# A down slab's first subtraction, the last broadcast and the buffers of cached keys and values in an eight-core decoder layer

### What is the reference?

```python
def layer(...):
    xn = rmsnorm(x, norm_mix_g)
    u, v, bg, cg, xin, ga, gb = jnp.split(xn @ w_in, IN_SPLITS, axis=-1)
    v = layernorm(v, ln_v_g, ln_v_b)
    y_a = chunk_spatial_gate(u, v, w_spatial, b_spatial)
    conv, conv_state = causal_dwconv(cg * xin, conv_prev, conv_w)
    y_b = bg * conv
    merged = jax.nn.sigmoid(ga) * (y_a @ w_branch_a) + jax.nn.sigmoid(gb) * (y_b @ w_branch_b)
    h = x + merged @ w_mix_out
    h = h + cross_attn(rmsnorm(h, norm_x_g), k_mem, v_mem, w_q, w_x_out)
    h = h + jnp.square(jax.nn.relu(rmsnorm(h, norm_mlp_g) @ w_up)) @ w_down
    return h, v, conv_state

def cross_attn(hn, k, v, w_q, w_xo):
    q = (hn @ w_q).reshape(n, t, X_HEADS, X_HEAD_DIM)
    s = jnp.einsum("bthd,bmhd->bhtm", q, k) * (X_HEAD_DIM ** -0.5)
    p = jax.nn.softmax(s, axis=-1)
    o = jnp.einsum("bhtm,bmhd->bthd", p, v).reshape(n, t, D_MODEL)
    return o @ w_xo

# reference(): the layer runs on the prompts (memory keys and values from mem_prompt @ w_k, w_v)
# and on the samples (cached keys and values, 256 tokens a sample, 4 heads of 512), then
y_prompt = rmsnorm(hp, norm_final_g)
y_sample = rmsnorm(hs, norm_final_g)
```

### What does the change do?

Three parts. The list of VectorE puts `d2` of each group's first down slab before the last column's activation sums, and `d5` of it before `w3` and `w4`; products 7 and 6 wait for `w3` and `w4` by name. The last diagonal, broadcast and first scaling are cut into thirds of the tokens (`dgt`, `rbf`, `yt`). The key and value buffers go from 7 to 11: a new tile KX holds four, whose first loads are issued after `GB, 15` where the others' come after `mix, 0`, and the scratch for the descriptors of software DMA is set to 8192 bytes.

```diff
@@ -25,7 +25,7 @@
 OFF_U, OFF_V, OFF_B, OFF_C, OFF_XIN, OFF_GA, OFF_GB = 0, 1024, 2048, 3072, 4096, 5120, 7168
 SCALE = 512 ** -0.5
 NB = 3
-NKV = 7
+NKV = 11
 SLAB = 4096
 BLK = 1024
 TH = TO // 2
@@ -112,7 +112,7 @@
                 if i == 6 and fg == 3 and m:
                     o.append(("st3", m - 1))
                 o.append(("dm", fg, m, i))
-    o += [("st3", 7), ("rbf",)]
+    o += [("st3", 7)] + [("rbf", t) for t in range(NT)]
     return o
 
 
@@ -224,15 +224,18 @@
             if c:
                 o += [(n, fg, c - 1) for n in ("h1", "h2", "h3", "h4")]
             o.append(("ur", fg, 2 * c + 1))
+        o.append(("d2", fg, 0))
         o += [(n, fg, 7) for n in ("h1", "h2", "h3", "h4")]
         for m in range(8):
-            o += [(n, fg, m) for n in ("w3", "w4", "d2", "d5", "d1", "d4", "d3")]
+            o += [(n, fg, m) for n in (("w3", "w4", "d2", "d5") if m else ("d5", "w3", "w4"))]
+            o += [(n, fg, m) for n in ("d1", "d4", "d3")]
             if m < 7:
                 o += [("wp", fg, m + 1), ("w1", fg, m + 1)]
             o += [("d7", fg, m), ("d6", fg, m)]
             if fg == 3 and m:
                 o.append(("ss", m - 1))
-    o += [("ss", 7), ("rc", 3), ("dg", 3)] + [("y", k) for k in range(KC)]
+    o += [("ss", 7), ("rc", 3)] + [("dgt", t) for t in range(NT)] + [("yt", t) for t in range(NT)]
+    o += [("y", k) for k in range(1, KC)]
     return o
 
 
@@ -300,7 +303,7 @@
 
 
 def build_program():
-    nc = bass.Bass("TRN2", target_bir_lowering=False)
+    nc = bass.Bass("TRN2", target_bir_lowering=False, dynamic_dma_scratch_size=8192)
 
     def din(name, shape):
         return nc.dram_tensor(name, list(shape), F32, kind="ExternalInput").ap()
@@ -429,8 +432,10 @@
         WsT = CA[:, 512:1024].bitcast(BF16).rearrange("p (a g t) -> p a g t", a=2, g=4)
         sconvT = CA[:, 1024:1280].rearrange("p (c n) -> p c n", c=8)
         pss = CA[:, 1280:1536].rearrange("p (c b k) -> p c b k", c=8, b=16)
+        KX = sb("KX", [P, 2048])
         kvr = [t[:, c:c + 512].bitcast(BF16) for t, c in (
-            (rbc, 0), (rbc, 512), (CA, 0), (CA, 512), (CA, 1024), (S, 1156), (S, 1668))]
+            (KX, 0), (KX, 512), (KX, 1024), (KX, 1536), (rbc, 0), (rbc, 512), (CA, 0), (CA, 512), (CA, 1024), (S, 1156),
+            (S, 1668))]
         sts = UW[:, 7940:8196]
         rbm = sts[:, :]
         pns = sb("pns", [P, 256], BF16)
@@ -538,7 +543,7 @@
             for k in range(8, KC):
                 e.dma_start(out=R[:, k, :], in_=xT[k, :, 0:TO]).then_inc(xr_in[k], 16)
             for k in range(KC):
-                e.wait_ge(dve_op, DVE["y", k])
+                e.wait_ge(dve_op, DVE["y", k] if k else DVE["yt", NT - 1])
                 e.dma_start(out=y_o[k, :, :], in_=R[:, k, :]).then_inc(y_out, 16)
             e.wait_ge(y_out, 16 * KC)
             e.wait_ge(conv_out, 32)
@@ -561,7 +566,7 @@
                 need = PE[slabs[slab_before(i)][3]] if i >= NB else 0
                 loads.append((need, i, "w", i))
             for i, u in enumerate(kv_units):
-                need = PE[kv_units[i - NKV]] if i >= NKV else PE["mix", 0]
+                need = PE[kv_units[i - NKV]] if i >= NKV else PE["GB", 15] if i < 4 else PE["mix", 0]
                 loads.append((need, PE[u], u[0], i))
             for need, _, what, i in sorted(loads, key=lambda x: (x[0], x[2] != "w", x[1])):
                 if need:
@@ -575,7 +580,7 @@
                 else:
                     _, h, b = kv_units[i]
                     src = ck if what == "k" else cv
-                    if i == 0:
+                    if i == 4:
                         e.wait_ge(conv_out, 32)
                     e.dma_start(out=kvr[i % NKV], in_=src[h, b, :, :]).then_inc(kv_in[i % NKV], 16)
 
@@ -930,9 +935,11 @@
                         rhs = [M[:, c, TH:TO] for c in range(8)]
                     elif i == 7:
                         e.wait_ge(dve_op, DVE["d1", fg, m])
+                        e.wait_ge(dve_op, DVE["w3", fg, m])
                         wt, out, first = raw[:, 16:24, :], pair["a"], False
                         rhs = [HS[:, c, 1, :] for c in range(8)]
                     else:
+                        e.wait_ge(dve_op, DVE["w4", fg, m])
                         if m:
                             e.wait_ge(dve_op, DVE["d6", fg, m - 1])
                         else:
@@ -963,12 +970,11 @@
                                           start=(k == 2 * m and t == 0), stop=(k == 2 * m + 1), skip_group_check=True)
                     mm.then_inc(pe_unit, 1)
                 elif kind == "rbf":
-                    a = acc[0]
-                    e.wait_ge(dve_op, DVE["dg", 3])
-                    for t in range(NT):
-                        m = e.matmul(a[:, t, 0:NW], lhsT=ones_f[:, :],
-                                     rhs=dgz[:, 3 * t:3 * t + 3, :].rearrange("p i t -> p (i t)"), start=True, stop=True)
-                    m.then_inc(pe_unit, 1)
+                    t = u[1]
+                    e.wait_ge(dve_op, DVE["dgt", t])
+                    e.matmul(acc[0][:, t, 0:NW], lhsT=ones_f[:, :],
+                             rhs=dgz[:, 3 * t:3 * t + 3, :].rearrange("p i t -> p (i t)"), start=True,
+                             stop=True).then_inc(pe_unit, 1)
 
         @block.scalar
         def _(e):
@@ -1163,7 +1169,7 @@
                     if u[1] == 0:
                         e.wait_ge(ident_in, 16)
                     e.wait_ge(dve_op, DVE["rc", u[1]])
-                    e.tensor_tensor(out=dgz if u[1] == 3 else dg, in0=ident_f[:, :].unsqueeze(1).to_broadcast([P, 9, P]),
+                    e.tensor_tensor(out=dg, in0=ident_f[:, :].unsqueeze(1).to_broadcast([P, 9, P]),
                                     in1=rt[:, 0:9].unsqueeze(2).to_broadcast([P, 9, P]), op=ALU.mult).then_inc(dve_op, 1)
                 elif kind == "dgh":
                     e.tensor_scalar(out=dgh, in0=ident_f[:, P - 2:P], scalar1=rt[:, 9:10], scalar2=None,
@@ -1506,7 +1512,10 @@
                     fg, m, i = u[1], u[2], int(kind[1])
                     r = R[:, 2 * m:2 * m + 2, :].rearrange("p n (h a t) -> p n h a t", h=2, a=2)
                     e.wait_ge(pe_unit, PE["dm", fg, m, i])
-                    e.wait_ge(dve_op, DVE[u] - 1)
+                    before = {2: ("d6", fg, m - 1), 5: ("d2", fg, m), 1: ("d5", fg, m), 4: ("d1", fg, m), 3: ("d4", fg, m),
+                              7: ("d3", fg, m), 6: ("d7", fg, m)}[i]
+                    if m or i != 2:
+                        e.wait_ge(dve_op, DVE[before])
                     if i in (2, 5):
                         diag = R[:, 2 * m:2 * m + 2, :].rearrange("p n (h t) -> p (n h) t", h=2)[:, 0:4:3, :]
                         diag = diag.rearrange("p n (a t) -> p n a t", a=2)
@@ -1527,9 +1536,21 @@
                     else:
                         e.wait_ge(dve_op, DVE["ss", m - 1])
                         e.tensor_tensor(out=ss, in0=st3, in1=ss, op=ALU.add).then_inc(dve_op, 1)
+                elif kind == "dgt":
+                    t = u[1]
+                    e.wait_ge(dve_op, DVE["rc", 3])
+                    e.tensor_tensor(out=dgz[:, 3 * t:3 * t + 3, :],
+                                    in0=ident_f[:, :].unsqueeze(1).to_broadcast([P, 3, P]),
+                                    in1=rt[:, 3 * t:3 * t + 3].unsqueeze(2).to_broadcast([P, 3, P]),
+                                    op=ALU.mult).then_inc(dve_op, 1)
+                elif kind == "yt":
+                    t = u[1]
+                    e.wait_ge(pe_unit, PE["rbf", t])
+                    r = R[:, 0, t * NW:(t + 1) * NW]
+                    e.scalar_tensor_tensor(out=r, in0=r, scalar=gn[:, 3, 0:1], in1=acc[0][:, t, 0:NW], op0=ALU.mult,
+                                           op1=ALU.mult).then_inc(dve_op, 1)
                 elif kind == "y":
                     k = u[1]
-                    e.wait_ge(pe_unit, PE["rbf",])
                     e.scalar_tensor_tensor(out=t3(R[:, k, :]), in0=t3(R[:, k, :]), scalar=gn[:, 3, k:k + 1],
                                            in1=acc[0][:, :, 0:NW], op0=ALU.mult, op1=ALU.mult).then_inc(
                         dve_op, 1)
```

### What does the profiler show before the change?

One profiled execution on the slowest core, in us unless ns is written; L12 is line 12 of the kernel. 1 busy time (PEld: TensorE's weight loads), 2 busy tenths in 40 slices (PEclk: granted clock), 3 DMA queues, 4 the chain that ended last, 5 costly groups with the idle time before them and its releaser, 6 DMA issues.

```text
span 2281.9 us, 37147 instructions; the slowest of 8 cores (2268.2 to 2281.9 us)
## 1 busy us (share of the span) xinstructions
PE 2173.5 (95%) x15758; PEld 1419.4 (62%) x15758; DVE 956.0 (42%) x1061; ACT 329.6 (14%) x488; POOL 148.9 (7%) x284
## 2 busy tenths in 40 slices
PE   4999999999999999989999899999999999999994
PEld 2656666666666666556565566776677667766783
DVE  1273433222222221125336423762277227732676
ACT  2620110101110122111112411001100110011110
POOL 0000000000000000112221000000000000000000
PEclk8999999999999999999999999999999999999997
DMA  8645555454454595589999343443344433434444
GB/s 202 145 86 95 91 102 92 86 92 80 81 91 77 92 227 117 90 130 159 150 152 152 52 75 71 69 84 58 72 75 75 74 64 69 83 65 75 75 75 166
DMA packets 51280, 226.17 MB, mean 99 GB/s; under 512 B 6192, under 2 KB 8624, under 8 KB 32304
## 3 DMA queue, kind: packets, MB, share of 16 engines
q0 software_dynamic: 40320, 189.06, 49.0%
q1 hardware_dynamic: 10800, 34.75, 4.6%
HBM read 400.63 MB, written 12.20 MB: 181 GB/s over the span
## 4 chain that ended last, share of the span: by engine, by line
PE 87%; DMA 6%; DVE 3%; issue 2%; ACT 1%; POOL 0%; DVEq 0%; SPq 0%; ACTq 0%; POOLq 0%
PE PS L605 60%; PE PS L950 18%; DMA Z<-xT 2%; PE PS L637 2%; DMA wbuf<-w_mix 1%; DMA UW<-cv 1%; PE PS L720 1%; PE PS L708 1%; PE PS L869 1%; DMA rbc<-ck 1%; DVE BIG L1533 1%; PE PS L758 1%; PE PS L781 1%; DMA rbc<-cv 1%; PE PS L626 1%
## 5 line engine op out<-in xcount | busy, mean ns | idle before, releaser
L605 PE MATMUL PS<-BIG,wbuf 128*128 128x384 bf16 (+1 forms) x3840 | 635.4, 327 | 1.2 <-ACT UW L1079 1.2
L605 PE MATMUL PS<-Z,wbuf 128*128 128x384 bf16 x3648 | 602.5, 328 | 0.0
L605 PEld LDWEIGHTS PS<-BIG,wbuf 128*128 128x128 bf16 x3840 | 375.7, 98 | 253.7 <-issue 3.2
L605 PEld LDWEIGHTS PS<-Z,wbuf 128*128 128x128 bf16 x3648 | 356.8, 98 | 236.5 <-issue 5.8
L950 PE MATMUL PS<-M,wbuf 128*128 128x288 bf16 x2048 | 261.3, 286 | 7.9 <-DVE BIG L1513 7.5
L950 PEld LDWEIGHTS PS<-M,wbuf 128*128 128x128 bf16 x2048 | 200.0, 98 | 59.9 <-issue 9.3
L605 PE MATMUL PS<-M,wbuf 128*128 128x384 bf16 x1344 | 228.5, 326 | 4.9 <-DVE BIG L1381 1.9
L1462 DVE SCALAR_TENSOR_TENSOR UW<-PS,rbc 128x1152 f32<-128x1152 f32 x64 | 86.9, 1357 | 323.0 <-PE PS L605 314.0
L950 PE MATMUL PS<-UW,wbuf 128*128 128x288 bf16 x1536 | 199.8, 286 | 0.0
L1128 ACT ACTIVATE M<-UW 128x1152 bf16<-128x1152 f32 x64 | 74.4, 1163 | 755.2 <-DVE UW L1462 755.2
L605 PEld LDWEIGHTS PS<-M,wbuf 128*128 128x128 bf16 x1344 | 127.3, 97 | 86.1 <-issue 6.8
(11 more groups left out here) (185 smaller groups left out, 1325.9 us busy)
## 6 DMA issues: line engine op xcount, KB each, us to landing
wbuf<-w_up POOLq DMA_DIRECT2D x32, 1024.0 KB, 8.5
wbuf<-w_down POOLq DMA_DIRECT2D x32, 1024.0 KB, 9.1
UW<-ck POOLq DMA_DIRECT2D x45, 256.0 KB, 10.1
UW<-cv POOLq DMA_DIRECT2D x45, 256.0 KB, 9.3
Z<-xT SPq DMA_DIRECT2D x16, 577.0 KB, 10.2
BIG<-xT SPq DMA_DIRECT2D x16, 576.0 KB, 34.7
y<-BIG SPq DMA_DIRECT2D x16, 576.0 KB, 4.9
wbuf<-w_cx POOLq DMA_DIRECT2D x8, 1024.0 KB, 9.5
```

The costliest lines, as they stand in the source:

```text
L605: m = e.matmul(a[:, t, 0:w], lhsT=wb[:, k0 + k, col:col + P], rhs=src[:, k0 + k, t * NW:t * NW + w], start=(k == 0), stop=(k == nk - 1))
```

### What were the times without the change?

| what | value |
| --- | --- |
| time, median of the runs | 2285.48 us |
| time, lowest | 2284.09 us |
| the profiled execution: time, span of its slowest core | 2284.13 us, 2281.9 us |
| spans of the eight cores | 2268.2 to 2281.9 us |
| granted TensorE clock, mean by core | 0.983 to 0.986 |
| busy PE, DVE, ACT, POOL | 2173.5 us (95%), 956.0 us (42%), 329.6 us (14%), 148.9 us (7%) |
| chain that ended last | PE 87%, DMA 6%, DVE 3%, issue 2%, ACT 1% |
| issue to landing, median: `UW<-ck` (256 KB), `w_mix` slab in the stretch from 780 to 1100 us | 10.1 us, 14.9 us |
| TensorE waited for `DMA rbc<-cv` at L833 | 0.9 us, once |

### What did the forecast say?

The prediction took TensorE, busy for 95% of the span, to bound the kernel, so only waits on its queue or work behind its last product count. 2285.5 - 9 - 7 - 2 = 2267 us, 2258 to 2281 us in 8 of 10 cases.

### Did it help?

New time over old: 0.9944, so faster.

The change makes the kernel 0.56% faster: the ratio of the changed kernel's time to the time before is 0.9944, with a 95% interval of 0.992 to 0.9968. On 2285 us this is 12.8 us (7 to 18 us), or about 2272 us. In four of the six executions of the changed kernel one die ran at a lower granted clock; the ratio and all that follows leave them out, and the two others took 2270.08 and 2273.20 us.

What follows compares the result with a forecast made beforehand.

Steps and rivals of the forecast that it cites:

- the key and value buffers: TensorE's waits for cached keys and values, about 12.6 us: 10 us saved by eleven buffers, 9 us after about 1 us back.
- the first down slabs: Four feed-forward groups: the fourth product's 1.88 us wait for the subtraction at L1513 goes, 7.5 us in all, 7 taken.
- the end: Last diagonal, broadcasts and first scaling by thirds: first broadcast after about 0.5 us, scaling partly under later broadcasts; about 2 us less.
- the give-back: Ahead of attention: first four key/value loads meet the input's second read; mixing slabs behind them may give about 1 us back.
- VectorE's little slack: First down slab: VectorE has little slack before the next slab, so 7 us was taken of 7.5 us.
- The rival: 8192-byte descriptor scratch limits loads in flight; half a microsecond on 128 loads, 64 us, about 2340 us; slower by over 2%: 0.03.

### Why was the prediction right, and which term was mis-sized?

The forecast was 2267 us, within 2258 to 2281 us, from three savings on TensorE's path: 9 us net from the key and value buffers, 7 us from the first down slabs and 2 us from the end. Measured were about 2272 us (ratio 0.9944, 0.992 to 0.9968). All three savings came, and so did the one loss that was named. The term that missed by most is that loss, the give-back of the early loads, taken at 1 us and measured at 6.3 us.

**The main cause.** TensorE lost two kinds of waits. In the attention stage it no longer waits for cached keys and values: 12.6 us on the slowest core became 0.5 us, and with the buffers changed alone the stage fell to 454.6 to 455.9 us on every core, where it had been 458.1 to 470.7 us. In the four feed-forward groups it no longer stands for VectorE's first subtraction: with that order changed alone the kernel took 0.9965 of the time before, 8.0 us less. The buffers alone gave 6.4 us (0.9972), their loss counted in. Against these stands a new loss ahead of attention: the four loads that the extra buffers allow early go through full DMA engines ahead of a slab of the output mixing, which TensorE then waits for.

**Keys and values, 10 us expected.** The stage gave 10.0 us in the mean of the cores and 15.6 us from slowest core to slowest core (469.8 to 454.2 us). The sum of the waits, 12.6 us, was a fair size for the slowest core, but it hides that the waits were unequal. Before, cores 1, 3, 5 and 7 spent 466.6 to 470.7 us in it and cores 0, 2, 4 and 6 spent 458.1 to 462.6 us. The slow core of a pair (0 and 1, 2 and 3, and so on) was the one that came to the stage later, each core's time counted from its own first instruction: so it was in all four pairs before the change, and in seven of the eight pairs of two other runs with seven buffers (the order of the down slabs changed alone, the descriptor scratch changed alone). In the eighth the two cores came to it within 0.5 us of each other. With eleven buffers the difference is gone. The Trainium skill, "HBM Reference", "Specifications (TRN2)", says that the two cores of a domain share its bandwidth. That agrees with the pairs, but no run here ran one core of a pair alone, so that the memory is the place of the contest is argued and not shown. The time is that of the slowest core, and there two misses partly cancelled, which was luck: the stage gave 15.6 us where 10 were taken, and the stretch ahead of it took back 8.0 us (156.0 to 164.0 us) where 1 was, which leaves 7.6 us of the 9 us net.

**The give-back, 1 us expected, 6.3 us measured.** This is the step that failed. The prediction had the collision and the place of it, and put it at about 1 us without a row for the size. Before the change TensorE waited 0.8 us there. That wait was small because the slab, 32.46 us on its way, landed just after it was needed; there was no slack left, so that what the engines had to move ahead of it showed. Four loads write 1 MB; at the 208 to 261 GB/s of that stretch this is 4 to 5 us, an estimate from these rows. The slab took 39.09 us, 6.6 us more, and TensorE waited 7.5 us. On top came the clock. The granted clock fell from 1.00 to 0.50 (2.4 to 1.2 GHz) during the wait and came back once TensorE worked again, which cost another 1.6 us (9.39 against 7.82 us for 48 matmuls). The Trainium skill, "TensorE: Matmul & The Clock Gate", "Part 1: The HAM clock gate (the "warmup" mystery)", says that the throttled state is the default and activity releases it; the trace agrees. Two runs settle the cause. With the same four loads let go after the ninth mixing product, all else as in the change, the mean wait was 1.6 us (4.9 us in the change; 7.1 us with the buffers alone on the same chip as this run), the stretch was 157.2 us where it was 161.8 us, and the kernel took 0.9911 of the time before. With the smaller descriptor scratch alone, the mean wait was 0.9 us.

**The first down slabs, 7 us expected, 7.9 us measured.** Each of the four stops cost 2.0 us and not 1.88: in the old order the second slab began 15.76 us after the first (1419.63 to 1435.39 us), in the new one 13.72 us. What was held back for VectorE's little slack was not needed. From the last column's sums to the end of the first slab VectorE runs almost without idle time and hands over the next slab's sum in time.

**The end, 2 us expected, 1.4 us measured, 0.8 us with the stores.** This term was taken too large. VectorE's diagonal, its first third alone, took 0.57 us ahead of the broadcasts where the whole took 1.37 us, and two thirds of the first scaling lay under them, as said. But the broadcasts took 4.19 us and not 3.67 us. The granted clock was 0.50 at their start in both kernels, after TensorE had been idle or only lightly busy; before, it was back at 1.00 for the end of the six matmuls (2254 us, core 3), and on the slowest core now it was 0.50 to their end. The last scaling then starts 24.4 us after the reciprocal, where it was 25.8 us, and from there to the end it takes 8.5 us in the mean where it took 7.9. This longer tail comes with the buffers and not with the thirds: it was 9.3 us with the buffers alone, and 8.0 and 8.1 us in those two runs with seven buffers. With eleven buffers the two cores of a pair come to their stores closer together, but that the stores then stand in each other's way was not tried.

**The rival.** Named as the strongest way to a slower kernel was the descriptor scratch cut to 8192 bytes, at 2340 us. It does nothing that shows: with it alone the kernel took 2286.94 us beside 2286.95 us.

### What carries over to other kernels?

A prefetch that is let go earlier can be paid by what stands behind it on the same DMA engines, as the slab of the output mixing did here. Before placing it, look for the stretch in which the DMA share is 1.0 and for a load in it that lands just in time: a small wait there means no slack, not a small price. Here the same buffers with their first four loads placed after that stretch took 0.9911 of the time before, on another chip than the 0.9944 of the change as it stands.

### What did the runs show of the hardware that was not expected?

Of two neighbouring cores, the one that came later to the stage with many loads waited more in it, in 11 of 12 pairs with seven buffers (before the change, for the `cv` tiles in UW, 7.5 to 9.3 us in all on cores 1, 3, 5 and 7 against 2.8 to 3.6 us on cores 0, 2, 4 and 6), so that a lag of 1.3 to 4.3 us at its start grew to 9.4 to 14.4 us at its end. Why it is the later one, no run shows. These times are counted from each core's own first instruction. With four more buffers the two cores of every pair took the same time in it to within 0.8 us in the change, 0.9 us with the buffers alone, and 1.7 us with the first four loads let go later.
